# Next head's gate projections and scans interleaved with the current head's transposes, scores and state updates in an eight-core HGRN2 trunk layer

### What does this kernel compute?

```python
def hgrn2_branch(zq, zf_fwd, zf_bwd, zi, zog, lb, norm_g, s0_fwd, s0_bwd):
    heads = lambda a: a.reshape(B, T, N_HEADS_A, HEAD_A)
    def gate(zf, lbd):
        f = lbd + (1.0 - lbd) * jax.nn.sigmoid(zf)
        return heads(jnp.log(f)), heads(1.0 - f)
    q, v = heads(zq), heads(zi)
    logf_f, k_f = gate(zf_fwd, lb[0]); logf_b, k_b = gate(zf_bwd, lb[1])
    o_f, S_f = hgrn2_scan(q, k_f, v, logf_f, s0_fwd)       # S_t = diag(f_t) S_{t-1} + k_t v_t^T, o_t = S_t^T q_t
    o_b, S_b = hgrn2_scan(flip(q), flip(k_b), flip(v), flip(logf_b), s0_bwd)
    o = o_f + flip(o_b)
    o = o * lax.rsqrt(jnp.mean(o * o, axis=-1, keepdims=True) + EPS) * norm_g
    return o * jax.nn.silu(zog), S_f, S_b

def trunk_layer(...):
    h = rmsnorm(x, norm1_g) * (1.0 + scale1) + shift1
    zq, zf_fwd, zf_bwd, zi, zog, zpool, zga, zgb = jnp.split(h @ w_in, SPLITS, axis=-1)
    o_a, S_f, S_b = hgrn2_branch(...)
    o_b = pooled-minus-self of zpool, then a 128 x 128 product per channel group
    merged = sigmoid(zga) * (o_a @ w_branch_a) + sigmoid(zgb) * (o_b @ w_branch_b)
    x = x + gate1 * (merged @ w_out)
    x = x + gate2 * SwiGLU(rmsnorm(x, norm2_g) * (1.0 + scale2) + shift2)
```

### What does the change do?

In the list, the first head's tr and sc move from among the output-gate projections (zog) to the head loop. In the loop, a head's tr and sc now stand at its start, with the next head's pf between them; the next head's gl, pq and gs stand between the current head's state updates; the norm (nm) of the previous head stands between the state products, and its on items between scans, keys and pool projections; po and end come last. Head 3's tr and sc come behind the loop, with the norm sums of head 2 and the first merge gate among them. The chunk factors ein, eout and mcol get two copies, taken in turn by head, and the waits before their writes are put off by one head. What is computed is unchanged.

```diff
@@ -111,34 +111,29 @@
               ("mod", 0, 1), ("pf", 0, 0), ("mod", 0, 2), ("pf", 0, 1), ("pf", 0, 2), ("gl", 0)]
     order += [("pq", 0, tg) for tg in range(3)]
     order += [("gs", 0, 0), ("gs", 0, 1), ("v", 0), ("v", 1), ("v", 2), ("ge", 0, 0), ("v", 3), ("v", 4), ("v", 5), ("ge", 0, 1),
-              ("v", 6), ("v", 7), ("v", 8), ("v", 9), ("zog", 0), ("zog", 1), ("tr", 0, 0, 0), ("tr", 0, 0, 1)]
-    order += [("sc", 0, tg, 0) for tg in range(3)]
-    order += [("zog", 2), ("tr", 0, 1, 0), ("tr", 0, 1, 1)]
-    order += [("sc", 0, tg, 1) for tg in range(3)]
-    order += [("zog", 3), ("ada", 4)]
+              ("v", 6), ("v", 7), ("v", 8), ("v", 9), ("zog", 0), ("zog", 1), ("zog", 2), ("zog", 3)]
     zp = [("zp", i) for i in range(NT)]
     p1 = [[("p1", g, tg) for tg in range(3)] for g in range(4)]
     p2 = [[("p2", g, tg) for tg in range(3)] for g in range(4)]
+    ada = [[("ada", 4)], [], [("ada", 5)]]
     for hh in range(3):
         nx = hh + 1
         on = [[("on", hh - 1, tg)] if hh >= 1 else [] for tg in range(3)]
-        order += [("u", hh, 0, 0), ("u", hh, 0, 1), ("st", hh, 0)] + on[1] + [("pf", nx, 0)]
-        if hh == 2:
-            order.append(("ada", 5))
-        order += [("u", hh, 1, 0), ("u", hh, 1, 1), ("st", hh, 1)] + on[2] + [("pf", nx, 1)]
-        order += [("u", hh, 2, 0), ("u", hh, 2, 1), ("st", hh, 2), ("pf", nx, 2)]
-        order += [("gl", nx), ("end", hh)] + [("pq", nx, tg) for tg in range(3)]
-        order += [("gs", nx, 0), ("gs", nx, 1), ("po", hh, 0), ("po", hh, 1), ("ge", nx, 0), ("po", hh, 2), ("nm", hh, 0)]
-        order += zp[3 * hh:3 * hh + 2] + [("ge", nx, 1), zp[3 * hh + 2], ("nm", hh, 1)]
-        if hh == 2:
-            order.append(("ada", 6))
-        order += [("tr", nx, 0, 0), ("tr", nx, 0, 1)] + [("sc", nx, tg, 0) for tg in range(3)]
-        order += [("tr", nx, 1, 0), ("tr", nx, 1, 1)] + [("sc", nx, tg, 1) for tg in range(3)]
-        order += [("on", hh, 0), ("nm", hh, 2)]
-    order += [zp[9], ("u", 3, 0, 0), ("u", 3, 0, 1), ("st", 3, 0), ("on", 2, 1), ("mg", 0, 0), ("u", 3, 1, 0), ("u", 3, 1, 1),
-              ("st", 3, 1), ("on", 2, 2)] + p1[0] + [("u", 3, 2, 0), ("u", 3, 2, 1), ("st", 3, 2)] + p2[0] + p1[1]
-    order += [("mg", 0, 1)] + p2[1] + [("ada", 7), ("mg", 0, 2), ("ada", 8), ("end", 3), ("po", 3, 0), ("po", 3, 1), ("nm", 3, 0),
-                                      ("po", 3, 2), ("nm", 3, 1), ("on", 3, 0)] + p1[2]
+        nm = [[("nm", hh - 1, tg)] if hh >= 1 else [] for tg in range(3)]
+        order += [("pf", nx, 0), ("tr", hh, 0, 0), ("tr", hh, 0, 1)] + [("sc", hh, tg, 0) for tg in range(3)]
+        order += [("tr", hh, 1, 0), ("tr", hh, 1, 1)] + ada[hh] + [("pf", nx, 1)] + [("sc", hh, tg, 1) for tg in range(3)]
+        order += [("u", hh, 0, 0), ("u", hh, 0, 1), ("st", hh, 0), ("pf", nx, 2), ("gl", nx)] + nm[0] + [("pq", nx, 0)]
+        order += [("u", hh, 1, 0), ("u", hh, 1, 1), ("st", hh, 1), ("gs", nx, 0)] + nm[1] + nm[2]
+        order += [("pq", nx, 1), ("pq", nx, 2), ("u", hh, 2, 0), ("u", hh, 2, 1), ("st", hh, 2)] + on[0]
+        order += [("gs", nx, 1), ("ge", nx, 0)] + on[1] + zp[3 * hh:3 * hh + 3] + on[2] + [("ge", nx, 1)]
+        order += [("po", hh, 0), ("po", hh, 1), ("po", hh, 2), ("end", hh)]
+    order += [zp[9], ("ada", 6), ("tr", 3, 0, 0), ("tr", 3, 0, 1)] + [("sc", 3, tg, 0) for tg in range(3)]
+    order += [("nm", 2, 0), ("nm", 2, 1), ("tr", 3, 1, 0), ("tr", 3, 1, 1), ("nm", 2, 2), ("mg", 0, 0)]
+    order += [("sc", 3, tg, 1) for tg in range(3)]
+    order += [("u", 3, 0, 0), ("u", 3, 0, 1), ("st", 3, 0), ("on", 2, 0)] + p1[0] + [("u", 3, 1, 0), ("u", 3, 1, 1),
+              ("st", 3, 1), ("on", 2, 1), ("mg", 0, 1), ("u", 3, 2, 0), ("u", 3, 2, 1), ("st", 3, 2), ("on", 2, 2)]
+    order += p2[0] + p1[1] + [("mg", 0, 2)] + p2[1] + [("ada", 7), ("ada", 8), ("end", 3)]
+    order += [("po", 3, 0), ("po", 3, 1), ("nm", 3, 0), ("po", 3, 2), ("nm", 3, 1), ("on", 3, 0)] + p1[2]
     order += [("nm", 3, 2), ("on", 3, 1), ("on", 3, 2), ("mg", 1, 0)] + p2[2] + [("mg", 1, 1)] + p1[3]
     order += [("mg", 1, 2)] + p2[3] + [("ada", 9)]
     for n_ in range(8):
@@ -295,9 +290,9 @@
         lsv = alloc("lsv", [128, NT], F32)
         h1c = alloc("h1c", [128, NT], F32)
         lin = alloc("lin", [128, 2, NT], F32)
-        ein = alloc("ein", [128, 2, NT], F32)
-        eout = alloc("eout", [128, 2, NT], F32)
-        mcol = alloc("mcol", [128, 2, NT], F32)
+        ein = alloc("ein", [128, 2, 2, NT], F32)
+        eout = alloc("eout", [128, 2, 2, NT], F32)
+        mcol = alloc("mcol", [128, 2, 2, NT], F32)
         pwb = alloc("pwb", [128, 4, 128], BF16)
         sqb = alloc("sqb", [128, 4, 512], BF16)
         rstd = alloc("rstd", [128, T], F32)
@@ -773,15 +768,15 @@
                     act.wait_ge(a_lno, 1)
                     act.activation(LFt[:, dr, 8:8 + T], BBt[:, dr, :], AF.Exp, bias=lnom[:, dr * 4 + hh:dr * 4 + hh + 1],
                                    scale=-1.0 if dr == 0 else 1.0).then_inc(a_ex, 1)
-                    if hh >= 1:
-                        act.wait_ge(p_mc, 2 * hh)
-                        act.wait_ge(v_S, 20 * hh)
-                        act.wait_ge(p_sb, 18 * hh)
-                        act.wait_ge(p_end, 10 * hh)
+                    if hh >= 2:
+                        act.wait_ge(p_mc, 2 * (hh - 1))
+                        act.wait_ge(v_S, 20 * (hh - 1))
+                        act.wait_ge(p_sb, 18 * (hh - 1))
+                        act.wait_ge(p_end, 10 * (hh - 1))
                     last_of = BBt[:, 0, :].rearrange("p (c t) -> p c t", t=CH)[:, :, CH - 1]
                     act.wait_ge(p_lm, 2 * hh + dr + 1)
-                    act.activation(ein[:, dr, :], lin[:, dr, :], AF.Exp, bias=0.0, scale=1.0).then_inc(a_cs, 1)
-                    act.activation(eout[:, dr, :], last_of if dr == 0 else h0c[:, 1, :], AF.Exp, bias=0.0,
+                    act.activation(ein[:, hh % 2, dr, :], lin[:, dr, :], AF.Exp, bias=0.0, scale=1.0).then_inc(a_cs, 1)
+                    act.activation(eout[:, hh % 2, dr, :], last_of if dr == 0 else h0c[:, 1, :], AF.Exp, bias=0.0,
                                    scale=1.0).then_inc(a_cs, 1)
                     act.wait_ge(a_ex, 4 * hh + 2 * dr + 1)
                     act.wait_ge(a_cs, 4 * hh + 2 * dr + 2)
...
@@ -1071,10 +1066,10 @@
                                            ALU.add).then_inc(p_lm, 1)
                     if dr == 1:
                         pool.wait_ge(a_cs, 4 * hh + 4)
-                        if hh >= 1:
-                            pool.wait_ge(v_S, 20 * hh)
-                        pool.tensor_tensor(mcol[:, 0, 1:NT], ein[:, 0, 1:NT], eout[:, 0, 0:NT - 1], ALU.mult).then_inc(p_mc, 1)
-                        pool.tensor_tensor(mcol[:, 1, 0:NT - 1], ein[:, 1, 0:NT - 1], eout[:, 1, 1:NT],
+                        if hh >= 2:
+                            pool.wait_ge(v_S, 20 * (hh - 1))
+                        pool.tensor_tensor(mcol[:, hh % 2, 0, 1:NT], ein[:, hh % 2, 0, 1:NT], eout[:, hh % 2, 0, 0:NT - 1], ALU.mult).then_inc(p_mc, 1)
+                        pool.tensor_tensor(mcol[:, hh % 2, 1, 0:NT - 1], ein[:, hh % 2, 1, 0:NT - 1], eout[:, hh % 2, 1, 1:NT],
                                            ALU.mult).then_inc(p_mc, 1)
...
```

More of the change, by code:

```diff
@@ L973, in _ @@
                             elif (dr, c) in ((0, 0), (1, 7)):
-                                dve.scalar_tensor_tensor(Xb[:, dr, c, :], s0t[:, hh, dr, :], ein[:, dr, c:c + 1], U, ALU.mult,
+                                dve.scalar_tensor_tensor(Xb[:, dr, c, :], s0t[:, hh, dr, :], ein[:, hh % 2, dr, c:c + 1], U, ALU.mult,
                                                          ALU.add).then_inc(v_S, 1)
@@ L978, in _ @@
                                 dve.wait_ge(v_S, v_s_of(hh, dr, cp))
-                                dve.scalar_tensor_tensor(Xb[:, dr, c, :], Xb[:, dr, cp, :], mcol[:, dr, c:c + 1], U,
+                                dve.scalar_tensor_tensor(Xb[:, dr, c, :], Xb[:, dr, cp, :], mcol[:, hh % 2, dr, c:c + 1], U,
                                                          ALU.mult, ALU.add).then_inc(v_S, 1)
@@ L1085, in _ @@
                         pool.wait_ge(d_small, N_SMALL)
-                        pool.tensor_scalar(sbf[:, 0, 0, :], s0t[:, hh, 0, :], ein[:, 0, 0:1], None, ALU.mult,
+                        pool.tensor_scalar(sbf[:, 0, 0, :], s0t[:, hh, 0, :], ein[:, hh % 2, 0, 0:1], None, ALU.mult,
                                            ALU.bypass).then_inc(p_sb, 1)
-                        pool.tensor_scalar(sbf[:, 1, 7, :], s0t[:, hh, 1, :], ein[:, 1, 7:8], None, ALU.mult,
+                        pool.tensor_scalar(sbf[:, 1, 7, :], s0t[:, hh, 1, :], ein[:, hh % 2, 1, 7:8], None, ALU.mult,
                                            ALU.bypass).then_inc(p_sb, 1)
@@ L1094, in _ @@
                                 pool.wait_ge(v_S, v_s_of(hh, dr, cp))
```

(6 more changed lines are left out.)

### What did one profiled run look like?

How to read it: one execution, slowest core, us unless ns; L and a number is a source line. 1 busy time by engine, 2 the same in 40 slices (tenths; PEclk the granted TensorE clock), 3 DMA queues, 4 the chain that set the end, 5 groups by cost and what they waited for, 6 DMA issues and landing times.

```text
span 758.5 us, 11843 instructions; the slowest of 8 cores (745.7 to 758.5 us)
## 1 busy us (share of the span) xinstructions
PE 623.4 (82%) x3858; PEld 342.1 (45%) x3920; DVE 279.8 (37%) x487; ACT 252.7 (33%) x416; POOL 110.5 (15%) x185
## 2 busy tenths in 40 slices
PE   0043897968687677889999869999999999999995
PEld 0021344544344443545555334555555555444464
DVE  0004472385857622534334453222121221111333
ACT  0155853474738225112222556211111111112111
POOL 0000120665637313000000000000000000000000
PEclk9999999987869688989999988999999999999998
DMA  8895352550516857497537023454555322000203
GB/s 168 208 190 97 89 123 55 86 90 2 91 19 114 137 167 208 112 221 168 98 67 143 1 48 65 94 94 94 102 111 113 69 40 38 2 0 1 112 33 135
DMA packets 25514, 72.13 MB, mean 95 GB/s; under 512 B 3312, under 2 KB 12016, under 8 KB 21488
## 3 DMA queue, kind: packets, MB, share of 16 engines
q0 software_dynamic: 6912, 44.57, 34.3%
q1 hardware_dynamic: 18544, 26.81, 11.8%
HBM read 108.07 MB, written 7.86 MB: 153 GB/s over the span
## 4 chain that ended last, share of the span: by engine, by line
PE 69%; issue 7%; DMA 6%; DVE 6%; ACT 5%; SPq 3%; POOL 2%; DVEq 0%; ACTq 0%; POOLq 0%
PE ps L478 41%; PE ps L675 12%; PE ps L660 4%; PE ps L651 3%; SPq L1133 3%; DMA ring<-w_mrg 3%; PE ps L528 3%; ACT hT L726 2%; POOL Xb L1104 2%; DVE ntmp L892 2%; DMA ring<-w_ada 1%; PE ps L492 1%; DMA pw<-poolw 1%; PE ps L516 1%; DVE kT L925 1%
## 5 line engine op out<-in xcount | busy, mean ns | idle before, releaser
L478 PE MATMUL ps<-hT,ring 128*128 128x512 bf16 (+1 forms) x1784 | 346.8, 353 | 16.7 <-DMA ring<-w_mrg 7.6
L478 PEld LDWEIGHTS ps<-hT,ring 128*128 128x128 bf16 x1824 | 181.2, 100 | 175.6 <-issue 37.4
L1031 DVE TENSOR_TENSOR actT<-ps,silt 128x512 bf16<-128x512 f32 (+1 forms) x66 | 39.7, 602 | 146.8 <-PE ps L478 138.6
L844 ACT ACTIVATE silt<-ps 128x512 f32<-128x512 f32 (+1 forms) x66 | 34.6, 526 | 143.3 <-PE ps L478 142.8
L675 PE MATMUL ps<-actT,fow 128*128 128x512 bf16 (+1 forms) x390 | 71.7, 343 | 0.3
L1024 DVE SCALAR_TENSOR_TENSOR xT<-ps,modT,xT 128x512 f32<-128x512 f32 (+1 forms) x48 | 31.3, 660 | 94.7 <-PE ps L675 72.9
L710 ACT ACTIVATE sqb<-xT 128x512 bf16<-128x512 f32 (+1 forms) x48 | 25.9, 555 | 107.5 <-DVE xT L1024 74.2
L675 PEld LDWEIGHTS ps<-actT,fow 128*128 128x128 bf16 x396 | 38.8, 98 | 32.9
L492 PE MATMUL ps<-scT,ring 128*128 128x2 bf16 x384 | 11.9, 165 | 45.1 <-ACT scT L685 38.5
L660 PE MATMUL ps<-mergedT,ring 128*128 128x512 bf16 (+1 forms) x190 | 38.4, 364 | 0.2
L528 PE MATMUL ps<-ring,hT 128*128 128x512 bf16 x157 | 36.3, 389 | 0.9 <-ACT sqb L804 0.4
(11 more groups left out here) (120 smaller groups left out, 611.3 us busy)
## 6 DMA issues: line engine op xcount, KB each, us to landing
ring<-w_ada POOLq DMA_DIRECT2D x12, 1024.0 KB, 11.5
ring<-wffin POOLq DMA_DIRECT2D x11, 1024.0 KB, 8.3
xT<-x SPq DMA_DIRECT2D x8, 1024.0 KB, 18.7
ring<-w_mrg POOLq DMA_DIRECT2D x8, 768.0 KB, 8.8
fow<-wffout POOLq DMA_DIRECT2D x6, 704.0 KB, 11.1
y<-xT SPq DMA_DIRECT2D x8, 512.0 KB, 3.0
ring<-w_head POOLq DMA_DIRECT2D x4, 768.0 KB, 10.1
invb<-invc SPq DMA_DIRECT2D x4, 640.0 KB, 8.7
```

The lines of the kernel that those rows point to most:

```text
L478: ins = pe.matmul(pt[:, 0:n], w[:, kc, :], hT[:, kc, t0:t0 + n], start=kc == 0, stop=kc == KC - 1)
L844: act.activation(silt[:, N[it] % 2, 0:n], ps_of(it, 0)[:, 0:n], AF.Silu, bias=0.0, scale=1.0).then_inc(a_ff, 1)
L1031: dve.tensor_tensor(actT[:, j, t0:t0 + n], ps_of(it, 1)[:, 0:n], silt[:, N[it] % 2, 0:n], ALU.mult).then_inc(v_act, 1)
```

### How fast was the old version?

| | before |
|---|---|
| measured time, median of 3 runs | 764.37 us |
| span of the profiled execution, slowest core | 758.5 us |
| TensorE busy | 623.4 us (82%) |
| VectorE busy | 279.8 us (37%) |
| ScalarE busy | 252.7 us (33%) |
| GpSimd busy | 110.5 us (15%) |

### What was expected?

Neither TensorE nor VectorE was taken as full; a ring of waits between them and ScalarE set the head stretches. These went from 119.7 to 121.5 us, with about 2 us lost and won elsewhere: 766 us, between 750 and 782 us.

### Faster or slower?

New time over old: 1.0185, so slower.

| | before | changed |
|---|---|---|
| measured time, median | 764.51 us | 778.09 us |
| ratio to before, 95% interval | | 1.0185 (1.0159 to 1.0212) |
| span of the profiled execution, slowest core | 758.5 us | 777.4 us |
| mean span of the eight cores in it | 752.1 us | 769.4 us |

A forecast was written before the change was run, and what follows sets the result against it.

The forecast's parts named there:

- the sum: Whole kernel: head stretches at 121.5 us in place of 119.7 us, about 2 us lost and 2 us won around head 3: 766 us.
- what leaves: Head stretches: VectorE's 4.25 us wait for the logarithm and TensorE's 3.55 us bank wait go, about 23 us over three heads.
- the first norm sum: From head 1 on, it holds a state-product bank until ScalarE passes the new logarithms; second state product 3 to 5 us late.
- the output products: They wait for banks freed by the previous head's last normalisation, which VectorE reaches late; TensorE idles about 6 us.
- heads 1 and 2: Stretches of the two heads that have a previous head: estimated at 43.5 us each.
- a term put at nothing: Ahead of head 0: no cost was forecast there; head 0's own stretch was estimated at 34.5 us.
- the rest: Around head 3: finishing head 2 between its transposes and scores costs perhaps 2 us; earlier pooling is worth about 2 us.
- second copy of the chunk factors: Waits before the factors' writes: the copy removes only waits that were not last; no time was put on it.
- the gate projection between transposes and scores: Backward direction of a head: one part, 3.62 us, enters there, and VectorE has nothing to do under it.

### Why was the prediction right in its kind and wrong in its size?

The prediction was 766 us, 2 us more than before, between 750 and 782 us, most likely within 2%. The kernel took 778.09 us, 1.85% more (1.59 to 2.12%): inside the range, 12 us from the centre. The mechanisms were named; the loss came out some seven times as large as the sum gave.

**The main cause.** The previous head's three norm sums and three normalisations stand inside the chain from a head's logarithms to the next head's keys. Heads 1 and 2, which have a previous head, take 46.6 and 47.6 us in place of 38.8 and 40.7 us, 14.7 of the 17.3 us by which the mean core is longer in the trace. With these items put together where VectorE waits for the backward scores, and all else left, the two heads took 39.0 and 38.8 us and the kernel 1.0043 of the time before, in place of 1.0185.

**Right: what leaves.** It was said that VectorE would no longer stand 4.25 us for the logarithm and TensorE 3.55 us for a bank held by the norm. Both waits stood in all three heads of the order before (3.90 to 4.25 and 2.93 to 3.56 us on core 0), and both are gone.

**Right in kind: the first norm sum.** It was said to hold a bank of the state products until ScalarE is through the logarithms, 3 to 5 us. TensorE waited 2.91 us there; with that norm sum alone moved behind the second state product, heads 1 and 2 became 3.1 and 2.9 us shorter and the kernel took 1.0063 of the time before.

**Right in kind: the output products.** They were said to wait about 6 us for the normalisations. They waited 4.54 us. With the normalisations ahead of the backward scan that wait went and the heads became 3.0 and 3.2 us shorter, while a wait of 4.67 us for VectorE's copy of the keys showed beneath it: VectorE's order, and not the bank alone, sets the head.

**Wrong in size: heads 1 and 2.** Each was forecast at 43.5 us. From key copy to key copy they took 46.6 and 47.6 us, 3.1 and 4.1 us more. The sum took a part of the gate projection at 3.62 us; between the transposes and scores it took 5.21 us. The query projections behind the norm sums took 5.33 us at a granted clock of 0.54 of full speed, near the lower of its two levels (1.2 GHz of 2.4), after a stretch of 6.0 us in which TensorE had worked 0.91 us. And the second and third norm sums, which the sum left out, wait 2.17 us for state updates with those projections behind them, so that the third state update comes 2.13 us late on VectorE. A wait was charged once and cost twice: itself, and the slower clock behind it. With the first norm sum moved, so that the wait of 2.91 us was gone, the query projections took 3.8 and 4.7 us in the two heads in place of 5.2 us (mean of the eight cores). On the Trainium skill's page "TensorE: Matmul & The Clock Gate", section "A second HAM failure mode: psum-queue depth-cycling", small idle times of TensorE while it cycles through PSUM banks make its clock swing between the two levels; the trace agrees that it swings, here behind waits on banks of 2 to 5 us: in head 1 the granted clock is 1.00 up to 187 us, 0.54 from 193 to 199 us, 1.00 again, and 0.50 from 209.4 to 212 us.

**Wrong: the sum itself.** The terms that were named add up to more than the head times that were written down. Take 7.8 us of waits out of each stretch of before (37.4, 38.6 and 43.7 us, from one head's state products to the next), put the 3.62 us of gate projection into each, and in heads 1 and 2 some 4 us for the norm sum and 6 us for the output products: that estimate is 33.2, 44.4 and 49.5 us, together 127 us, where 34.5, 43.5 and 43.5 us were written, together 121.5 us. Cut in nearly that place, at the first state update of each head (means of the eight cores), the three stretches took 37.8, 38.7 and 42.7 us before and 34.0, 47.8 and 50.5 us in the changed kernel.

**Wrong: a term put at nothing.** The forecast has no cost ahead of head 0, though its transposes and scores move behind all output-gate projections. VectorE now stands 21.92 us there in place of 9.80 us before the first key copy (core 0, before and then changed):

```profile
119.89 0.89 DVE L945 COPY ktok<-ps 128x1024 bf16<-128x1024 bf16 x2 [9.80 <-PE ps L552]
134.17 0.89 DVE L940 COPY ktok<-ps 128x1024 bf16<-128x1024 bf16 x2 [21.92 <-PE ps L547]
```

The first state update comes 6.2 us later (145.4 in place of 139.2 us). Head 0 gives 3.8 us of this back, where 2.9 us were forecast; by this cut heads 1 and 2 lose 9.1 and 7.8 us, and behind them 2.0 us come back. Together these are the 17.3 us by which the mean core is longer.

**Right in sign: the rest.** Around head 3, +2 and -2 us were forecast and +4.0 and -4.7 us measured: both about twice as large, so that their sum came out by luck. The second copy of the chunk factors, said to matter to no last wait, gave 1.0001 of the time before when tried alone.

**Where the gain of interleaving went.** Even in the better order, with the norm sums and normalisations where VectorE waits, heads 1 and 2 together are only 1.7 us shorter than before (77.8 for 79.5 us). And on seven of the eight cores head 3 then waits for the store of head 2's states, up to 10.10 us. That store runs beside three weight loads: it landed in 11.1 us with them and in 3.2 us with the loads held back. The Trainium skill's page "Trainium Kernel Development and Optimization", section "Key Constraints", says that transfers issued from the SP, ACT and POOL queues run on the same 16 DMA engines and interleave; these two landing times agree. Holding the loads back did not help the time (1.0060 against 1.0043 of before), for VectorE then waited 8.30 us for the pooling loads. Whether another order of the loads keeps the gain stays open.

**Not the cause: the gate projection between transposes and scores.** With it taken out from there the kernel took 1.0218 of the time before, and VectorE's idle time moved from the backward scores (6.28 to 2.71 us) to the second state updates (2.60 to 7.62 us).

### What carries over to other kernels?

When every engine walks one list, look at each moved item for two things: which bank it takes from whose turn, and behind what its reader stands in that reader's own order. Work that is put off from one iteration to the next belongs where the engine that does it would stand still anyway, not between the steps that the next iteration waits for; the same items made two heads 14.7 us longer in one place and not longer at all in another. And add up the terms of a forecast stretch by stretch, between the same two events in both orders, with a term for what is moved ahead of the first stretch: here the written head times were some 6 us below their own terms.

### What was not expected of the hardware?

A part of the gate projection that took 3.62 us at a granted clock of 1.00 in the order before took 5.21 us in the changed order, at a granted clock of 0.69 in the stretch around it, behind waits of TensorE of 3.71 and 0.53 us for VectorE's copies. A store of 320 KB that lands in 3.2 us took 11.1 us beside three loads of 1 MB from another queue.
